# A two-layer decoder step with retrieved experts: the samples' attention over their caches in the second tile's gathers, and h spread behind the first scores of layer 1

**Profiler page.** One profiled execution on the slowest core, in us unless ns is written; L12 is line 12 of the kernel. 1 busy time (PEld: TensorE's weight loads), 2 busy tenths in 40 slices (PEclk: granted clock), 3 DMA queues, 4 the chain that ended last, 5 costly groups with the idle time before them and its releaser, 6 DMA issues.

```text
span 1112.8 us, 11605 instructions; the slowest of 8 cores (1063.0 to 1112.8 us)
## 1 busy us (share of the span) xinstructions
PE 872.4 (78%) x2905; PEld 437.1 (39%) x2905; DVE 559.9 (50%) x1354; ACT 387.7 (35%) x1063; POOL 317.4 (29%) x293
## 2 busy tenths in 40 slices
PE   7999998887787767767766668878898997765665
PEld 6899453443342424323221223334455553111111
DVE  4622166365555556555556565554443126765344
ACT  4531024333434344343433344343341123333223
POOL 1100014433243434334332333334300003433330
PEclk8999998998898999989898998999999998999998
DMA  8999838999999999999999999999957616999994
GB/s 257 314 332 293 263 105 276 331 339 339 332 332 345 327 346 337 333 340 335 336 337 339 337 327 350 332 339 339 368 207 273 255 57 226 330 345 330 332 362 198
DMA packets 49858, 339.35 MB, mean 305 GB/s; under 512 B 7304, under 2 KB 7392, under 8 KB 9848
## 3 DMA queue, kind: packets, MB, share of 16 engines
q0 software_dynamic: 39984, 276.66, 71.6%
q1 hardware_dynamic: 9808, 61.94, 16.9%
HBM read 343.62 MB, written 2.62 MB: 311 GB/s over the span
## 4 chain that ended last, share of the span: by engine, by line
DMA 49%; PE 31%; issue 6%; DVE 6%; ACT 5%; POOL 1%; ACTq 0%; DVEq 0%; SPq 0%; POOLq 0%
DMA ring<-in_uv,expert 42%; PE ps L668 11%; DMA late<-in_uv,expert 5%; PE ps L568 4%; PE ps L555 3%; DVE ring L1395 3%; PE ps L904 3%; DMA cV<-in_cacheV 2%; POOL ring L483 1%; PE ps L588 1%; ACT diag L1058 1%; PE ps L725 1%; PE ps L526 1%; PE ps L528 1%; PE ps L527 1%
## 5 line engine op out<-in xcount | busy, mean ns | idle before, releaser
L668 PE MATMUL ps<-ring,diag 128*128 128x512 f32 (+2 forms) x992 | 495.6, 633 | 199.1 <-ACT diag L1058 198.3
L483 POOL DMA_INDIRECT ring<-in_uv,expert x248 | 283.1, 1142 | 592.4 <-PE ps L668 443.1
L1395 DVE SCALAR_TENSOR_TENSOR ring<-ring,hrow 128x1024 f32<-128x1024 f32 x200 | 245.1, 1226 | 264.9 <-DMA ring<-in_uv,expert 261.5
L668 PEld LDWEIGHTS ps<-ring,diag 128*128 128x128 f32 (+2 forms) x992 | 155.4, 172 | 509.0 <-issue 508.9
L1050 ACT ACTIVATE coef<-coef,stat 128x1 f32<-128x1 f32 x208 | 61.8, 297 | 335.7 <-DVE ring L1395 312.9
L1052 ACT ACTIVATE coef<-coef,gate 128x1 f32<-128x1 f32 x264 | 78.4, 297 | 24.4
L1395 DVE SCALAR_TENSOR_TENSOR ring<-ring,xr 128x1024 f32<-128x1024 f32 x48 | 58.7, 1225 | 55.5 <-DMA ring<-in_uv,expert 54.7
L1058 ACT ACTIVATE diag<-ident,coef 128x128 f32<-128x128 f32 x128 | 51.6, 403 | 19.0 <-ACT coef L1052 0.9
L568 PE MATMUL ps<-ring,uT 128*128 128x512 f32 (+1 forms) x128 | 56.7, 594 | 0.0
L1058 ACT ACTIVATE diag<-twin,coef 128x80 f32<-128x80 f32 (+1 forms) x136 | 48.3, 355 | 20.6 <-ACT coef L1052 0.9
L555 PE MATMUL ps<-xT,ring 128*128 128x208 f32 x256 | 47.3, 341 | 0.2 <-ACT uT L1010 0.2
(11 more groups left out here) (254 smaller groups left out, 820.8 us busy)
## 6 DMA issues: line engine op xcount, KB each, us to landing
late<-in_peer_q SPq DMA_DIRECT2D x13, 1024.0 KB, 8.3
ring<-in_w_in_v SPq DMA_DIRECT2D x8, 1024.0 KB, 22.6
ring<-in_w_in_u SPq DMA_DIRECT2D x8, 1024.0 KB, 34.1
ring<-in_w_out SPq DMA_DIRECT2D x8, 1024.0 KB, 19.9
ring<-in_uv,expert POOLq DMA_INDIRECT x248, 18.8
ring<-in_peer_q SPq DMA_DIRECT2D x3, 1024.0 KB, 5.0
late<-in_w_k SPq DMA_DIRECT2D x3, 1024.0 KB, 11.4
late<-in_w_v SPq DMA_DIRECT2D x3, 1024.0 KB, 10.7
```

What stands on the lines that cost most here:

```text
L483: pool.indirect_dma_start(places(slot(n)), None, i[f"uv{layer}"], bass.IndirectOffsetOnAxis(expert[:, u, k:k + 1], 0), bounds_check=last_e ...
L668: last = pe.matmul(ps[0:outs, bank + half, :], diag[:, n % DIAGS, 0:outs], places(slot(n))[:, at:at + 512], start=(u == units[0] and k == ...
L1395: dve.scalar_tensor_tensor(out=places(slot(n))[:, 0:D], in0=places(slot(n))[:, 0:D], scalar=1.0, in1=h, op0=ALU.mult, op1=ALU.mult, accum_ ...
```

**Timings so far.**

- time, median of 3 runs: 1115.91 us (1112.32 to 1127.76)
- profiled execution: 1114.34 us
- its span on the slowest core: 1112.8 us (cores: 1063.0 to 1112.8)
- PE, DVE, ACT, POOL busy: 78%, 50%, 35%, 29%
- DMA, mean: 305 GB/s, 339.35 MB
- chain that ended last: DMA 49%, PE 31%, issue 6%, DVE 6%, ACT 5%

**Computes.**

```python
def trunk(x, attend, p):
    for layer in range(2):
        if layer < 1:
            mix, rows = mixer_a(rmsnorm(x, a_norm), ...)
        else:
            kv = shared_kv(x, p['kv_norm'], p['w_kv'])
            mix = mixer_b(rmsnorm(x, b_norm), kv, w_q, w_o, slopes, attend)
        x = x + mix
        x = x + peer(rmsnorm(x, ffn_norm[layer]), ...)
    return rmsnorm(x, final_norm), ...

def dilated_attn_sample(q, k_new, v_new, cache, window, dil, slopes):
    keys = concatenate([cache[:, :, 0], k_new], axis=1)
    vals = concatenate([cache[:, :, 1], v_new], axis=1)
    ...
    s = einsum('bshe,bsthe->bhst', q, keys[:, idx]) * HD ** -0.5 - bias
    p = softmax(s)
    o = einsum('bhst,bsthe->bshe', p, vals[:, idx])

def peer_block(h, w_q, sub_keys, u_tab, v_tab):
    ...                                   # top 16 of 128 x 128 experts
    a = einsum('td,thkd->thk', h, u_tab[expert])
    coef = softmax(top_s) * gelu(a)
    return einsum('thk,thkd->td', coef, v_tab[expert])
```

**Patch.** The samples' steps move from the stretch between the layers into batches 12 to 19 of the second tile, with the query blocks of the first tile at batches 6 to 8, ahead of the key blocks at 9 to 11. The caches load during these batches into places that the w_q blocks have left, keys first, values over the same places. The layer-1 weights are queued in another order. In layer 1, h is spread behind the first scores, its second and third part within the first unit's batches. Some banks and orders change with that, and a root's function is called once ahead of the final norm.

```diff
+ISSUE = list(range(41)) + [44, 45, 46, 41, 42, 43] + list(range(47, BLOCKS))
+KV_PLACES, SS_PLACE = (8, 10), 15
-VALUES_AT = (((0, 0), (0, 256), (1, 0)), ((3, 0), (3, 256), (1, 0)))
+VALUES_AT = (((0, 0), (0, 256), (1, 0)), ((6, 0), (6, 256), (7, 0)))
-KEY_AT = {6 + n: n for n in range(AC)}
-VALUE_AT = {13 + 2 * g: g for g in range(NG)}
-BQ_AT = {12 + n: n for n in range(AC)}
+BQ_AT = {6 + n: (2 * n, 2 * n + 1) for n in range(AC // 2)}
+KEY_AT = {9 + n: (2 * n, 2 * n + 1) for n in range(AC // 2)}
+VALUE_AT = {13 + g: g for g in range(NG)}
...
+                 44: (so_full, 1), 45: (so_full, 1), 46: (sT_full, 1)}
...
+            for n in ISSUE:
+                if n == 44:
+                    sp.wait_ge(scores_full, PH)
+                    sp.dma_start(sbias[:], i["sbias"]).then_inc(sbias_loaded, 16)
                     sp.wait_ge(last_opened, 1)
...
+                    for b in range(2):
+                        sp.wait_ge(bq_full, 2 * b + 2)
+                        sp.dma_start(cK[b][:], i["cacheKT"][:, b]).then_inc(cache_loaded, 16)
+                    sp.wait_ge(sm_full, 1)
+                    for b in range(2):
+                        sp.dma_start(cV[b][:], i["cacheV"][:, b]).then_inc(cache_loaded, 16)
                     sp.wait_ge(values_done, U1 * TOP)
-                    sp.dma_start(cKT[:], i["cacheKT"]).then_inc(cache_loaded, 16)
-                    sp.dma_start(cV[:], i["cacheV"]).then_inc(cache_loaded, 16)
-                    for t, s in ((sbias, "sbias"), (dist, "dist"), (sel, "sel"), (reps, "reps")):
+                    for t, s in ((dist, "dist"), (sel, "sel"), (reps, "reps")):
                         sp.dma_start(t[:], i[s]).then_inc(att_loaded, 16)
...
@@ TensorE: sample_scores, turn_samples, sample_values and turn_sample_outputs hold the products that stood between the layers @@
+            def sample_scores():
+                pe.wait_ge(queries_placed, 1)
+                pe.wait_ge(cache_loaded, 16 * 2)
+                pe.wait_ge(k_moved, AC)
+                pe.wait_ge(scores_read, U1)
...
+            def sample_values():
+                pe.wait_ge(sT_moved, 1)
+                pe.wait_ge(cache_loaded, 16 * 4)
+                pe.wait_ge(val_moved, 2)
...
             for u in range(U1):
                 for b in range(NB_UNIT):
...
+                    for nth in BQ_AT.get(step(u, b), ()):
+                        query_block(nth)
+                    for nth in KEY_AT.get(step(u, b), ()):
+                        key_block(nth)
+                    if step(u, b) == 12:
+                        sample_scores()
                     if step(u, b) in VALUE_AT:
                         value_block(0, VALUE_AT[step(u, b)])
+                    if step(u, b) == 15:
+                        turn_samples()
+                    if step(u, b) == 17:
+                        sample_values()
+                    if step(u, b) == 18:
+                        turn_sample_outputs()
             pe.wait_ge(scores_read, U1)
+            pe.wait_ge(samples_placed, 1)
...
+            value_block(1, 0)
             pe.wait_ge(k_moved, AC + 1)
...
-            value_block(1, 0)
             value_block(1, 1)
+            value_block(1, 2)
...
             for h in range(2):
                 query1(h)
-                spread_own(h)
                 turn_query1(h)
             scores(U1)
-            query1(2)
-            spread_own(2)
-            turn_query1(2)
-            query1(3)
-            turn_query1(3)
+            spread_own(0)
+            for h in range(2, 4):
+                query1(h)
+                turn_query1(h)
             scores(U1 + 1)
...
+                    if (u, b) == (U1, 0):
+                        spread_own(1)
+                    if (u, b) == (U1, 2):
+                        spread_own(2)
...
@@ ScalarE: in the second tile's batches; exponents(U1) after the second query; the root's function ahead of its use @@
+                    if step(u, b) == 10:
+                        gather_sample_queries()
+                    if step(u, b) == 14:
+                        sample_exponents()
+                    if step(u, b) == 16:
+                        move_sample_probabilities()
+                    if step(u, b) == 18:
+                        move_sample_outputs()
...
-            exponents(U1)
+                if h == 1:
+                    exponents(U1)
...
+            act.activation(stat[:, 53:54], ones[:, 0:1], ACT.Sqrt)
...
@@ VectorE @@
+                    if step(u, b) == 13:
+                        sample_maximum()
+                    if step(u, b) == 18:
+                        sample_outputs()
+                    if step(u, b) == 19:
+                        place_samples()
...
-            mean_of_row_squares(6, own, 34, 35)
             dve.wait_ge(hT1_full, 1)
             dve.tensor_tensor(hT1[:], ps[:, 4, 0:DC * T1].rearrange("p (c t) -> p c t", c=DC),
                               gcol[:, 3, :].unsqueeze(2).broadcast_to((P, DC, T1)), ALU.mult).then_inc(hT1_made, 1)
+            mean_of_row_squares(6, own, 34, 35)
...
+            route(U1)
             keep_own(0)
-            keep_own(1)
-            route(U1)
-            keep_own(2)
...
+                    if (u, b) == (U1, 1):
+                        keep_own(1)
+                    if (u, b) == (U1, 3):
+                        keep_own(2)
```

More of the change, by code:

```diff
@@ L82 @@
 PLACE_OF = [(n + 2) % MIXER for n in range(25)] + [10, 13, 9, 11, 12, 14, 0, 16, 13, 9, 11, 12, 14, 8, 10, 15]
-for _n in range(len(PLACE_OF), BLOCKS):
-    PLACE_OF.append(PLACE_OF[_n - 9])
+PLACE_OF += [16, 13, 9, 8, 10, 15, 11, 12, 14, 16, 13]
+ISSUE = list(range(41)) + [44, 45, 46, 41, 42, 43] + list(range(47, BLOCKS))
+KV_PLACES, SS_PLACE = (8, 10), 15
 S = 8
@@ L169, in routing_at @@
     elif u == U1:
-        todo = [(u + 1 + k // 8, k % 8 // 2)] if k % 2 == 0 else []
+        todo = [(u + 1, (2, 4, 5, 6).index(k))] if k in (2, 4, 5, 6) else [(u + 2, k // 2 - 4)] if k >= 8 and k % 2 == 0 else []
     else:
@@ L223, in build @@
         assert end <= cursor["at"]
[L225 to L229, removed]
+        (S2, pT, dist, sel), end = share(places_at, ("S2", [P, 2, NG, T0]), ("pT", [P, 2, 2, NG * P]), ("dist", [P, NG, T0]),
+                                         ("sel", [OWN0 + T1, T1]))
         assert end <= places_at + 4 * S * BLK
+        cK = [at_address(f"cK{b}", places_at + 4 * BLK * r, [P, 2, CKEYS]) for b, r in enumerate(KV_PLACES)]
+        cV = [at_address(f"cV{b}", places_at + 4 * BLK * r, [P, 7, HPG * HD]) for b, r in enumerate(KV_PLACES)]
+        Ss = at_address("Ss", places_at + 4 * BLK * SS_PLACE, [NSR, SCOLS])
         xr_at = cursor["at"]
         xr = place("xr", [P, 2, D])
-        (Ss,), end = share(cursor["at"], ("Ss", [NSR, SCOLS]))
         hrow = place("hrow", [P, 2, D])
-        assert end <= cursor["at"]
         xg_hi = at_address("xg_hi", xr_at, [P, DC, TV], F32R)
@@ L251, in build @@
                                     ("kroots", [P, B0]), ("reps", [T1, 3 * P]))
-        (aq,), _ = share(cursor["at"], ("aq", [P, AC, 2 * NQ]))
-        q0T, qAT, qBT = place("q0T", [P, HP, P]), place("qAT", [P, 2, PH, A]), place("qBT", [P, 2, PH, B0 - A])
+        (sbias,), end = share(cursor["at"], ("sbias", [NSR, SCOLS]))
+        (psT, pN, sO), end2 = share(cursor["at"], ("psT", [P, KBLOCKS, NSR]), ("pN", [NEW, NG, NSR]), ("sO", [NSR, AW]))
+        assert max(end, end2) <= cursor["at"] + 4 * HP * P
+        q0T = place("q0T", [P, HP, P])
+        oT, Qd = at_address("oT", cursor["at"] + 448, [P, AC, T1]), at_address("Qd", cursor["at"] + 2112, [P, AC, NSR])
+        qAT, qBT = place("qAT", [P, 2, PH, A]), place("qBT", [P, 2, PH, B0 - A])
         assert end <= cursor["at"]
@@ L328, in build @@
             "pp_full", "pp_in", "pp_exp", "pp_out", "pT_full", "pT_moved", "po_full", "o_moved"))
-        sm_full, sm_out, sm_in, sm_exp, sT_full, sT_moved, so_full, so_moved, sO_turned = (sem(n) for n in (
-            "sm_full", "sm_out", "sm_in", "sm_exp", "sT_full", "sT_moved", "so_full", "so_moved", "sO_turned"))
+        sm_full, sm_out, sm_in, sm_exp, sT_full, sT_moved, so_full, so_moved, sO_turned, samples_placed = (sem(n) for n in (
+            "sm_full", "sm_out", "sm_in", "sm_exp", "sT_full", "sT_moved", "so_full", "so_moved", "sO_turned", "samples_placed"))
         x2_full, x2_moved, hq_ready, hT1_full, hT1_made = (sem(n) for n in ("x2_full", "x2_moved", "hq_ready", "hT1_full", "hT1_made"))
@@ L376, in _ @@
             load_x(0)
-            n = 0
-            for name, blocks in STREAM:
-                if name == "w_o":
+            for n in ISSUE:
+                name = [x for x, _ in STREAM if FIRST_BLOCK[x] <= n][-1]
+                if n == 44:
+                    sp.wait_ge(scores_full, PH)
+                    sp.dma_start(sbias[:], i["sbias"]).then_inc(sbias_loaded, 16)
                     sp.wait_ge(last_opened, 1)
@@ new lines, in _ @@
+                if room(n):
```

(178 more changed lines are left out.)

43 lines of the change are left out of this document (16 added, 27 removed).

**Effect.** New time over old: 0.9901, so faster.

| | before | after |
|---|---|---|
| time, median | 1113.5 us (1111.11 to 1139.7, 10 runs) | 1101.75 us (1100.4 to 1127.48, 9 runs) |
| after / before | | 0.9901, 95% interval 0.9885 to 0.9917 |
| span of the profiled execution | 1112.8 us | 1099.9 us |

The change saves 11.0 us (9.2 to 12.8 by the interval). The ratio leaves out the runs in which the cores of one die show a lower granted clock and take some per cent longer. In both profiles core 3 is the slowest.

What follows compares the result with a forecast made beforehand. TensorE was taken to bound the stretch between the layers, DMA engines (99% busy) the second tile. Gains of about 25 us, less loads of 11 to 12 or about 9, net about 14.5: 1101 us, likely 1091 to 1109.

Steps and rivals of the forecast that it cites:

- w_o starts some 21 us earlier: Between the layers: with the samples' steps out of TensorE's chain, w_o starts near 861 us, not 882.17.
- 11 to 12 us at the gathers' rate, about 9 at 430 GB/s: Second tile: cost of moving 3.9 MB of caches and bias there, at 337 GB/s or at the loads' rate alone.
- The samples' work on TensorE should hide: Second tile: the samples' 17.6 us, spread over seven batches of about 12.5 us, hide with eight gathers in flight.
- The forecast's way to a slower kernel: Second tile: samples' steps delay values, ring places free late, 17.6 us show beside the loads' 12; about 1120 us.
- Two spreads leave, 2.6 us: Before layer 1's first gather: two 1.98 us spreads leave, 0.75 us row moves each show; 2.6 us with earlier hT1.
- The table load at the tail, 1.3 us: At the tail: the root's table load goes ahead of time, saving 1.3 us.
- The sum: Whole kernel: gains of about 25 us less the cost of the moved loads, net about 14.5 us.
- its two prices: Second tile: the added loads cost 11 to 12 us at 337 GB/s, or about 9 at 430 GB/s.

**Why the prediction was right, and where it was off.**

**The main cause.** The change takes 21.3 us (mean of the cores; 21.6 on the slowest, core 3) out of the stretch between the layers, from the end of layer 0's values to the first product with w_o, and pays for it with 11.5 us (13.5) in the second tile's gathers, where the caches now load. The payment is bytes: with 0.39 MB of the caches loaded in place of 3.67 MB and all products in place, the gather stretch was 9.2 and 11.1 us shorter than in two kernels that load all. The work itself shows hardly at all: with that little loaded the stretch took 664.8 us with all of the samples' steps in it, and 663.0 in the kernel before with as little loaded and none of them. With all bytes loaded and the caches' products left out it took 676.0 us, no clear change from the 677.2 and 674.1 of two kernels that have them. The rest, 2.1 us ahead of layer 1's first gather and 2.1 us behind it, brings the mean of the cores, counted from the first gather, to 14.0 us and the profiled span of the slowest to 12.9 us; the timed saving is 11.0 us (9.2 to 12.8).

**"w_o starts some 21 us earlier", counted from the end of the values: right.** From the key blocks to w_o TensorE's order had no gap but the wait for the caches, so taking steps out of it shortened it by their durations. The forecast put w_o 33.7 us behind the end of the values; it came at 33.2 us on every core, and the w_o weights, queued behind 3 MB of others, were not waited for. The kernel before with little loaded parts the gain: 5.2 us was the wait, 16.1 us the samples' chain and the changed order around it (means of 54.5, 49.3 and 33.2 us). The forecast had the wait at the 4.15 us in which TensorE sat idle on core 3; it was 5.5 there, as the products behind the idle time ran 1.3 us slower.

**"11 to 12 us at the gathers' rate, about 9 at 430 GB/s": the mean fits the first, the slowest core paid more.** The added bytes are 3.67 MB of caches and 0.25 MB of bias. The DMA engines were 99% busy at 337 GB/s before and after, and the mean grew by 11.5 us. On core 3 the stretch grew by 13.5 us, and with little loaded it was 14.9 and 16.3 us shorter there than in two kernels that load all. So core 3's larger payment goes with the bytes too; why it pays more for them than the mean is not shown.

**"The samples' work on TensorE should hide": this is the step that failed at its edge, on one core.** It hid while gathers were in flight. But on core 3 of the profiled execution the products with the cached values ran at 818 to 826 us, and the last dot (VectorE's product of a gathered row with h) began at 834.7. Values queued behind those products, and from the last dot to the end of the values it took 6.5 us in place of 4.7: 1.8 us of the 13.5 are a backlog that the forecast had at zero. On the other seven cores it was 4.6 to 4.7 us, as before. With the same products in place core 3 had 5.6 us in the kernel with little loaded and 4.9 in the one with the spreads put back, and 4.7 with the caches' products left out. So how much of it shows differs from execution to execution. The forecast's way to a slower kernel, in which all of this work shows, did not come about.

**"Two spreads leave, 2.6 us": mis-sized.** A spread copies rows of h to all partitions by products on TensorE. The first gather of layer 1 moved by 2.1 us, and putting the spreads back cost 1.9 us (41.6 against 39.7 us from the first w_o product to that gather). Without a spread to cover them, the waits for the row moves were 0.77 us each, as allowed for. What was too large is the 1.98 us of a spread: its row overlaps those beside it, and from the query's end to the transposes behind the spread it was 1.75 us (912.08 to 913.83 us in the kernel before). Twice 0.23 us is the 0.5 by which the sum was too high. The gain was not lost again behind the first gather: 165.4 us from there to the end with the spreads back, 163.9 to 165.2 in three kernels without.

**"The table load at the tail, 1.3 us": right.** From the last addition into xq to the end the slowest core took 9.2 us (1112.8 less 1103.6) and now takes 7.9 (1099.9 less 1092.0). The other 0.8 us of the 2.1 behind the first gather (1.7 of 3.0 on core 3) are not accounted for.

**The sum.** That the forecast of 1101 us met 1101.75 so closely is in part luck: it started from 1115.91 us, the median of 3 runs, where 10 runs of the kernel before have 1113.5, and it took 14.5 us off where 11.0 were measured. On core 3 the gathers cost 13.5 us, where the sum, between its two prices, had about 10.4 (25 less 14.5), and the spreads gave 0.5 less. The other way, w_o came 0.6 us earlier than summed and the tail gained 1.7 more. With the first gather 0.3 us later that makes the 12.9 us of the two profiled executions; the 1.9 us between these and the timed saving stay open.

**What to carry to other kernels.**

Work that is moved from a serial stretch into a stretch bound by DMA engines costs its bytes there at about that stretch's own rate, and its products next to nothing; here that gave back about half of what had been won. Before a load is moved, split the old cost into the wait (5.2 us) and the chain of products (16.1 us): moving the products out earns; moving the load alone would, by these numbers, have cost 11 to earn 5 (an estimate, not run). And place the last of the moved products early enough that the queue behind them is empty when the last transfer lands: here it was not on one core of eight, which was the slowest.

**What was not expected of the hardware.**

A wait cost more than its idle time. In the kernel before, TensorE sat idle for 4.15 us on core 3 until the caches had landed, and its first products with them (L780) then took 4.92 us; with little loaded they followed the key blocks at once and took 3.62. The columns of these stretches of core 3 are the busy time of PE, PEld, DVE, ACT and POOL, then PEclk (the granted clock), DMA share and GB/s; two are of the kernel before, the third is of the kernel before with little loaded:

```profile
844.70:846.00 1.30, 1.23 (x2) 0.36 (x3) 0.00 (x0) 0.00 (x0) 0.00 (x0) 0.50 0.99 392
847.50:849.50 2.00, 2.00 (x6) 0.44 (x4) 0.00 (x0) 0.00 (x0) 0.00 (x0) 1.00 1.00 415
837.70:841.40 3.70, 3.70 (x11) 1.02 (x10) 0.32 (x1) 0.00 (x0) 0.56 (x1) 1.00 0.97 246
```

Behind the idle time the granted clock was 0.50, the lower of its two levels (1.2 GHz), and by 847.5 us it was back at 1.00 (2.4 GHz). Over the eight cores the idle time was 1.2 to 6.0 us. On six of them the same products took 4.9 to 5.5 us; on the other two, with 1.2 and 2.9 us idle, 3.6. Idle time and slower products together are, within 0.1 us on every core, what the stretch to w_o took beyond the 49.3 us with little loaded (50.6 to 57.0 us).

Cores that stream at the same time seem to share a rate. Core 3 of the kernel before, in two stretches of the same gathers:

```profile
760.00:800.00 40.00, 35.19 (x138) 18.32 (x137) 16.13 (x27) 13.74 (x45) 15.48 (x13) 1.00 0.99 344
800.00:812.00 12.00, 10.84 (x46) 6.46 (x45) 5.21 (x10) 5.22 (x17) 5.11 (x3) 1.00 1.01 421
```

and core 2 in the same two:

```profile
760.00:800.00 40.00, 33.00 (x113) 15.06 (x112) 16.04 (x26) 13.99 (x47) 8.69 (x8) 1.00 0.89 294
800.00:812.00 12.00, 10.82 (x72) 7.95 (x72) 4.53 (x12) 4.68 (x13) 0.87 (x2) 1.00 0.48 153
```

Core 3 rises from 344 to 421 GB/s when core 2 falls to 153, with its DMA engines full in both; after the change it rises from 336 to 394 (800 to 820 us) when core 2 falls from 336 to 124. If so, a load is dearer while the neighbour gathers too, which is when the caches now load. The Trainium skill's page "HBM Reference", in the section on specifications, has two cores share a domain's bandwidth, about 358 GB/s each when both stream and about 425 for one alone; these rows come near it (337, which is 6% less, and 421). That cores 2 and 3 are such a pair is read from their rates alone, with each core's time counted from its own start, and that the sharing is what made the idle times differ from core to core is not shown.
